# Linear attention with decode steps inside: decode products in another bank, transposes a step later, decode states by VectorE

### Which function is being tuned?

```python
def _gla_chunk_step(S, inp):                 # prompt
    q, k, v, lg = inp
    Bc = jnp.cumsum(lg, axis=-2)
    ...
    o = (jnp.einsum('bhcd,bhde->bhce', q * jnp.exp(Bc), S)
         + jnp.einsum('bhij,bhje->bhie', attn, v))
    bl = Bc[:, :, -1]
    S = (S * jnp.exp(bl)[..., None]
         + jnp.einsum('bhcd,bhce->bhde', k * jnp.exp(bl[:, :, None] - Bc), v))
    return S, o

def _gla_recurrent(q, k, v, lg, s0):         # decode
    def step(S, inp):
        qt, kt, vt, lt = inp
        S = S * jnp.exp(lt)[..., None] + jnp.einsum('bhk,bhv->bhkv', kt, vt)
        return S, jnp.einsum('bhk,bhkv->bhv', qt, S)
...
    o_b = rmsnorm(o_b, onorm_b) * jax.nn.silu(rb.astype(f32).reshape(bsz, t, HB, DVB))
```

### What was edited?

- TensorE's decode products (`decq`) are written to bank 0 (the gate rows' bank) and not to bank 1. They wait for ScalarE's read of the gate rows in place of VectorE's second `gtmp`. The waits of the other users of banks 0 and 1 follow.
- The transposes of the prompt's outputs (`oTb`) and their copy by ScalarE move from the end of a step to the start of the next.
- The new decode state is computed by VectorE in one fused multiply and add for each of 4 heads, behind the second `gtmp`. GpSimd's two operations on each state are gone.

```diff
--- before.py
+++ after.py
@@ -1629,7 +1629,7 @@
         b_z, b_ez, b_lt, b_sf, b_bl, b_eS, b_eB, b_khT, b_kT, b_kh, b_qt, b_at, b_atm = (sem(x) for x in "b_z b_ez b_lt b_sf b_bl b_eS b_eB b_khT b_kT b_kh b_qt b_at b_atm".split())
         b_o, b_kv, b_S, b_Sbb, b_ss, b_ol, b_or, b_on, b_ot, b_oT = (sem(x) for x in "b_o b_kv b_S b_Sbb b_ss b_ol b_or b_on b_ot b_oT".split())
         ld_G, st_G = [sem("ld_G%d" % i) for i in range(2)], [sem("st_G%d" % i) for i in range(2)]
-        b_vb, b_tm, b_Sg, b_Sn, b_qs, b_od, b_gq, b_fi, b_pf = (sem(x) for x in "b_vb b_tm b_Sg b_Sn b_qs b_od b_gq b_fi b_pf".split())
+        b_vb, b_tm, b_Sn, b_qs, b_od, b_gq, b_fi, b_pf = (sem(x) for x in "b_vb b_tm b_Sn b_qs b_od b_gq b_fi b_pf".split())
         f_p, f_e, f_w, f_l, f_s, f_o, v_a, v_d = (sem(x) for x in "f_p f_e f_w f_l f_s f_o v_a v_d".split())
 
 
@@ -1680,7 +1680,7 @@
             for b in range(16):
                 s = b % 2
                 if b >= 2:
-                    sp.wait_ge(b_Sg, b - 1)
+                    sp.wait_ge(b_Sn, b - 1)
                     sp.wait_ge(b_qs, b - 1)
                 sp.dma_start(out=Sg[s][:, :, :], in_=I["sg"][b].rearrange("h k v -> k h v")).then_inc(ld_G[s], 16)
                 if b >= 1:
@@ -1694,29 +1694,21 @@
         def pool_gla():
             pool.memset(Sb[:, :, :].rearrange("p h c -> p (h c)"), 0.0)
             pool.memset(Sbb[:, :, :].rearrange("p h c -> p (h c)"), 0.0).then_inc(b_zero, 1)
-            gd = gdec[:, :].rearrange("p (h b) -> p h b", h=4)
-            pool.wait_ge(b_ad, 3)
             for b in range(16):
-                s = b % 2
                 if b == 8:
                     pool.wait_ge(f_p, fill_no[("g", 19)] + 1)
                     pool.dma_start(out=wa[:, :, :], in_=I["w_a_out"].rearrange("(k p) n -> p k n", p=128)).then_inc(ld_wa, 16)
                 if b == 15:
                     pool.wait_ge(f_p, fill_no[("v", 16, 1)] + 1)
                     pool.dma_start(out=wga[:, :, :], in_=w_in_blk(GA, 1024)).then_inc(ld_wga, 16)
-                pool.wait_ge(ld_G[s], 16 * (b // 2 + 1))
-                if b >= 2:
-                    pool.wait_ge(st_G[s], 16 * (b // 2))
-                pool.tensor_tensor(out=Sgn[s][:, :, :], in0=Sg[s][:, :, :], in1=bc(gd[:, :, b], 256), op=ALU.mult).then_inc(b_Sg, 1)
-                pool.wait_ge(b_tm, 2 * b + 2)
-                pool.wait_ge(b_Sg, b + 1)
-                pool.tensor_tensor(out=Sgn[s][:, :, :], in0=Sgn[s][:, :, :], in1=gtmp[:, :, :], op=ALU.add).then_inc(b_Sn, 1)
 
 
         def pe_z(t):
             c0, n = TILES[t]
             if t:
                 pe.wait_ge(b_ez, t)
+            if t >= 4:
+                pe.wait_ge(b_od, t - 3)
             mm(PB[0][0:n, 0:512], lrbT[0:17, c0:c0 + n], wgk[0:17, :]).then_inc(b_z, 1)
 
         def pe_sums(t):
@@ -1733,7 +1725,7 @@
             n = TILES[t][1]
             pe.wait_ge(b_khT, t + 1)
             if t >= 3:
-                pe.wait_ge(b_od, t - 2)
+                pe.wait_ge(b_tm, 2 * (t - 2))
             for h in range(4):
                 i = tr(pbf(1)[0:n, h * 128:(h + 1) * 128], khT[:, h, 0:n], ident_b[:, :])
             i.then_inc(b_kT, 1)
@@ -1788,8 +1780,6 @@
                 pe.wait_ge(b_kh, min(b + 3, 17))
             else:
                 pe.wait_ge(b_tm, 2 * b + 1)
-            if b and half == 0:
-                pe.wait_ge(b_od, b)
             if b == 0:
                 pe.wait_ge(v_a, 1)
                 pe.wait_ge(v_d, 1)
@@ -1797,13 +1787,13 @@
 
         def pe_decq(b):
             s = b % 2
-            pe.wait_ge(b_tm, 2 * b + 2)
+            pe.wait_ge(b_ez, min(b + 4, 17))
             pe.wait_ge(ld_G[s], 16 * (b // 2 + 1))
             if b == 0:
                 pe.wait_ge(b_gq, 1)
             for h in range(4):
                 for half in range(2):
-                    i = mm(PB[1][:, 2 * h + half:2 * h + half + 1], Sg[s][:, h, half * 128:(half + 1) * 128], gq[:, h, b:b + 1])
+                    i = mm(PB[0][:, 2 * h + half:2 * h + half + 1], Sg[s][:, h, half * 128:(half + 1) * 128], gq[:, h, b:b + 1])
             i.then_inc(b_qs, 1)
 
         def pe_fill(f):
@@ -1845,6 +1835,8 @@
                     pe_fill(("v", 17, 0))
                     pe_fill(("v", 17, 1))
                     continue
+                if R >= 1:
+                    pe_oTb(R - 1)
                 if prep:
                     pe_sums(Q)
                     pe_fill(("v", Q, 0))
@@ -1869,10 +1861,10 @@
                 if dec:
                     pe_decv(b, 1)
                 pe_gate(step, 2)
-                if rec:
-                    pe_oTb(R)
                 if dec:
                     pe_decq(b)
+            pe_oTb(16)
+            pe.wait_ge(b_tm, 32)
             pe.wait_ge(b_fi, 1)
             pe.wait_ge(b_od, 16)
             mm(PB[0][:, 0:64], ones_f[:, :], gfin[:, 0, 0:64])
@@ -1952,7 +1944,7 @@
 
         def act_decq(b):
             act.wait_ge(b_qs, b + 1)
-            af(odecb[:, :, b], PB[1][:, 0:8], AF.Copy).then_inc(b_od, 1)
+            af(odecb[:, :, b], PB[0][:, 0:8], AF.Copy).then_inc(b_od, 1)
 
         def act_v(t):
             n = TILES[t][1]
@@ -1993,6 +1985,8 @@
                     act_lt(0)
                     act_v(17)
                     continue
+                if R >= 1:
+                    act_oTb(R - 1)
                 if prep:
                     act_sums(Q)
                     act_v(Q)
@@ -2007,10 +2001,9 @@
                     act_Sbb(R)
                 act_gate_at(step, 1)
                 act_gate_at(step, 2)
-                if rec:
-                    act_oTb(R)
                 if dec:
                     act_decq(b)
+            act_oTb(16)
             act.wait_ge(b_pf, 2)
             af(gfin[:, 1, 0:64], PB[0][:, 0:64], AF.Ln, scale=1.0 / 256, bias=eps_col[:, 0:1]).then_inc(b_ad, 1)
             act.wait_ge(b_ad, 4)
@@ -2069,6 +2062,16 @@
                 dve.wait_ge(b_Sn, b)
             tt(gtmp[:, 2 * half:2 * half + 2, :], PB[1][:, :].rearrange("p (h c) -> p h c", h=2),
                bc(decqb[:, 4 + 2 * half:6 + 2 * half, b], 256), ALU.mult).then_inc(b_tm, 1)
+
+        def dve_dec_state(b):
+            s = b % 2
+            dve.wait_ge(b_tm, 2 * b + 2)
+            dve.wait_ge(ld_G[s], 16 * (b // 2 + 1))
+            if b >= 2:
+                dve.wait_ge(st_G[s], 16 * (b // 2))
+            for h in range(4):
+                i = stt(Sgn[s][:, h, :], Sg[s][:, h, :], gdec[:, 16 * h + b:16 * h + b + 1], gtmp[:, h, :], ALU.mult, ALU.add)
+            i.then_inc(b_Sn, 1)
 
         def dve_v(t):
             n = TILES[t][1]
@@ -2129,6 +2132,7 @@
                 dve_gate_at(step, 1)
                 if dec:
                     dve_decv(b, 1)
+                    dve_dec_state(b)
                 dve_gate_at(step, 2)
             dve_gate_o(rest_units[0] - 1)
 
@@ -2411,7 +2415,7 @@
             af(hT[:, :, TS * t:TS * t + n], pbf(6 + t % 2).rearrange("p (k c) -> p k c", k=8)[:, :, 0:n], AF.Copy).then_inc(n_ev, 1)
 
         def act_mix():
-            act.wait_ge(b_Sg, 16)
+            act.wait_ge(b_Sn, 16)
             for v in range(8):
                 if v >= 2:
                     act.wait_ge(m_da, v - 1)
```

### What does the profiler show before the change?

How to read it: one execution, slowest core, us unless ns; L and a number is a source line. 1 busy time by engine, 2 the same in 40 slices (tenths; PEclk the granted TensorE clock), 3 DMA queues, 4 the chain that set the end, 5 groups by cost and what they waited for, 6 DMA issues and landing times.

```text
span 1643.4 us, 30027 instructions; the slowest of 8 cores (1630.1 to 1643.4 us)
## 1 busy us (share of the span) xinstructions
PE 1476.4 (90%) x9480; PEld 861.3 (52%) x9480; DVE 1006.6 (61%) x1740; ACT 798.3 (49%) x1943; POOL 374.7 (23%) x332
## 2 busy tenths in 40 slices
PE   3889878888883999999889999998999999999997
PEld 2658545555552455555554555554554554554543
DVE  4787658878873467666653233234577665665668
ACT  4685546656662777777754233334431320330335
POOL 2222255545532022322230222123000100100000
PEclk9997789979996988888879999999999999999999
DMA  9500221121107011231169222024923313223114
GB/s 172 155 1 2 43 27 40 28 53 28 40 27 130 18 52 52 72 83 52 52 112 185 77 65 64 26 78 102 271 61 52 45 20 51 28 38 45 27 34 198
DMA packets 94291, 111.31 MB, mean 68 GB/s; under 512 B 6382, under 2 KB 77550, under 8 KB 94070
## 3 DMA queue, kind: packets, MB, share of 16 engines
q0 software_dynamic: 44768, 37.28, 16.4%
q1 hardware_dynamic: 47556, 71.27, 14.0%
q10 hardware_dynamic: 1816, 0.85, 0.2%
HBM read 115.62 MB, written 31.04 MB: 89 GB/s over the span
## 4 chain that ended last, share of the span: by engine, by line
PE 56%; DVE 5%; issue 3%; ACT 2%; DMA 1%; DVEq 0%; POOL 0%; ACTq 0%; POOLq 0%; SPq 0%
PE pb L115 56%; DVE gtmp L124 1%; DMA wsl<-w_ffn_in 1%; DVE onb L132 1%; PE pb L118 1%; ACT L121 1%; DVE obT L124 1%; DVE fw L124 1%; ACT fE L121 0%; DVE cvf L132 0%; ACT jk L121 0%; DVE oaT L124 0%; DVE xr L124 0%; DMA y_p<-preF 0%; ACT sA L121 0%
## 5 line engine op out<-in xcount | busy, mean ns | idle before, releaser
L115 PE MATMUL pb<-hT,wsl 128*128 128x416 bf16 (+3 forms) x2336 | 411.8, 338 | 8.6 <-DVE cv L132 7.0
L115 PEld LDWEIGHTS pb<-hT,wsl 128*128 128x128 bf16 x2336 | 230.8, 101 | 179.1 <-issue 16.2
L121 ACT ACTIVATE preF<-pb 128x416 f32<-128x416 f32 x110 | 56.4, 522 | 277.5 <-PE pb L115 277.5
L115 PE MATMUL pb<-wsl,aT 128*128 128x512 bf16 (+1 forms) x748 | 164.2, 381 | 0.2 <-DVE aT L124 0.2
L124 DVE TENSOR_TENSOR x<-x,pb 128x512 f32<-128x512 f32 (+1 forms) x136 | 93.3, 686 | 56.6 <-PE pb L115 55.1
L115 PEld LDWEIGHTS pb<-wsl,aT 128*128 128x128 bf16 (+1 forms) x748 | 72.5, 98 | 91.1 <-issue 6.3
L132 DVE SCALAR_TENSOR_TENSOR cv<-pb,pq,cv 128x384 f32<-128x384 f32 (+4 forms) x216 | 107.1, 564 | 19.0 <-ACT cv L121 18.9
L124 DVE TENSOR_TENSOR aT<-gu,pb 128x416 bf16<-128x416 bf16 x110 | 62.0, 586 | 89.4 <-PE pb L115 51.0
L132 DVE SCALAR_TENSOR_TENSOR cvf<-preF,pw,cvf 128x2064 f32<-128x2064 f32 x44 | 104.2, 2368 | 4.6
L1713 POOL TENSOR_TENSOR Sgn<-Sgn,gtmp 128x1024 f32<-128x1024 f32 x16 | 37.9, 2371 | 243.8 <-DVE gtmp L124 243.8
L115 PE MATMUL pb<-wv,hT 128*128 128x512 bf16 (+1 forms) x288 | 91.4, 476 | 0.0
(11 more groups left out here) (331 smaller groups left out, 2951.1 us busy)
## 6 DMA issues: line engine op xcount, KB each, us to landing
wsl<-w_ffn_in POOLq DMA_DIRECT2D x22, 512.0 KB, 7.6
xst<-xp SPq DMA_DIRECT2D x16, 512.0 KB, 13.9
Sg<-sg SPq DMA_DIRECT2D x16, 512.0 KB, 4.7
ng_s<-Sgn SPq DMA_DIRECT2D x16, 512.0 KB, 3.2
x1d<-xr SPq DMA_DIRECT2D x16, 512.0 KB, 5.9
x<-x1d SPq DMA_DIRECT2D x16, 512.0 KB, 17.3
xr<-xp SPq DMA_DIRECT2D x15, 512.0 KB, 4.8
y_p<-preF SPq DMA_DIRECT2D x15, 512.0 KB, 2.7
```

The lines of the kernel that those rows point to most:

```text
L115: return pe.matmul(out, lhsT=lhsT, rhs=rhs, start=first, stop=last)
L121: return act.activation(out=out, in_=in_, func=func, **kw)
```

### How long did it take before?

| | before |
|---|---|
| time, median of 3 runs | 1642.48 us (1641.15 to 1788.16) |
| time of the profiled execution | 1645.03 us |
| its span, slowest of 8 cores | 1643.4 us |
| TensorE busy (matmul) | 1476.4 us, 90% |
| VectorE busy | 1006.6 us, 61% |
| ScalarE busy | 798.3 us, 49% |
| GpSimd busy | 374.7 us, 23% |

### What did the forecast say?

TensorE was taken to set the pace in the linear-attention stage, busy for 65.69 of 70 us. From 1642.5 us, 15 us for the wait and 3 us for the clock were subtracted: about 1624 us, range 1606 to 1636 us.

### Faster or slower?

Change in run time: -2.5%.

| | before | after |
|---|---|---|
| time, median | 1642.83 us (4 runs) | 1601.28 us (4 runs, 1601.23 to 1604.72) |
| ratio | | 0.9748, 95% interval 0.9728 to 0.9768 |
| span of the profiled execution, slowest core | 1643.4 us | 1599.7 us |
| spans of the eight cores | 1630.1 to 1643.4 us | 1588.9 to 1599.7 us |
| mean granted clock of the eight cores | 0.932 to 0.940 | 0.954 to 0.957 |

The kernel is 2.5% faster, 41.5 us. The gain lies in the GLA stage, the stretch of the decode steps. The decode steps can be timed by the starts of ScalarE's copies of the decode products. The first twelve of the sixteen copies, that is eleven whole steps, start at 585.27 to 785.89 us before and at 579.95 to 749.88 us after.

What follows compares the result with a forecast made beforehand.

Steps and rivals of the forecast that it cites:

- The wait: Decode steps: TensorE's decode products no longer start 0.94 us late behind VectorE's product; sixteen times that, 15 us gained.
- The clock: First value matmuls behind the decode products, 3.31 against 1.90 us: clock may fall less often; 22 us possible, 3 us counted.
- VectorE: Decode steps: four fused operations add about 1.7 us, about as much returns without GpSimd's overlap; neither ends on the path.
- The order of the transposes: Eight transposes go to the next step, when their input is ready; counted as moved, not added, with no price.
- The way to the other side: Fused operations ahead of the third gate's product hold its bank; VectorE becomes the pace, 27 us against 18, about 1651 us.

### Why was the prediction wrong?

The prediction was 1624 us with a range of 1606 to 1636 us; the time is 1601.28 us, faster than the range.

**The main cause.** More than half of what a decode step gained comes from TensorE's clock. Before, the decode products (sixteen matmuls of one column) shared a bank with VectorE's value product and waited for it, 0.94 us a step, right in front of their own 1.92 us. Behind them the granted clock fell from 2.4 to 1.2 GHz, in each of the eleven steps looked at. With the products in bank 0 there is no such pause, and the granted clock is 1.00 through these steps, against 0.87; TensorE's busy time for the same work fell by 26.2 us, where the steps together became 30.7 us shorter. Four extra matmuls in the pause of the kernel before, which leave the products as late as they were, brought the clock to 1.00, a step from 18.24 to 16.61 us and the kernel from 1642.8 to 1623.9 us. The rest of the way, to 15.45 us a step and 1601.3 us, is the wait itself and the new place of the transposes. A wait put back in front of the products of the changed kernel, 1.39 us long, gave 1640.5 us.

The Trainium skill, "TensorE: Matmul & The Clock Gate", section "What's actually happening", states that full clock is something that recent activity has to earn, with 1.2 and 2.4 GHz as the two levels. The traces agree: in the kernel before, the granted clock is 1.00 up to the pause and 0.50 behind the products that follow it.

**The wait: right, though a little small.** The prediction took 0.94 us times sixteen, 15 us, from the row of the wait. That wait shrank by 9.6 us in eleven steps, which is 14 us in sixteen. Between the kernel with the extra matmuls and the changed one, both at full clock, a step differs by 1.16 us, which would be 19 us in sixteen.

**The clock: the step that failed.** The prediction saw that the value matmuls behind the products ran at the lower level, said that all of 1.4 us a step would be 22 us, and then counted 3 us, "since the products alone keep the array nearly idle for 1.9 us". With the extra matmuls alone the clock was worth 1.63 us a step, 26 us in sixteen, and 19 us for the whole kernel. The reason given was wrong: the products alone do not lower the clock. They still take 1.84 us, and the granted clock is 1.00. The full price was also read from one group of matmuls only, though the sums and whatever else runs at the lower level are slow too (the sums take 1.11 us after, 1.41 to 2.05 us before). TensorE's busy time fell by 2.4 us a step; not all of it reached the time, as the new wait below shows.

**VectorE: half right.** The prediction held that the fused operations cost what the end of the collision with GpSimd gives back, 1.67 us each, and that neither is on the path. That is so: the four operations took 1.67 us, and with the fused states alone, in the kernel before, the time stayed at 1641.8 us. But the prediction looked at the collision that the trace showed, GpSimd's addition against the gate product, and that one cost nothing measurable. The other GpSimd operation, the multiply, fell into an idle stretch of VectorE before. With the decode products no longer held up, VectorE's product ahead of the prompt's state update comes 3.6 us behind the start of GpSimd's work and not 6.2 us; GpSimd's work lasts 4.6 us, so the two meet. With the new bank and order but the states on GpSimd, the kernel took 1627.7 us; with GpSimd's multiply merely started later, 1603.5 us. So taking GpSimd out of the way was worth about 27 us to the change as a whole, which the trace of the kernel before could not show as a wait.

**A new wait that was left out.** TensorE now waits 0.46 us a step for VectorE's update of the prompt's state, 5.1 us in eleven steps. It comes from TensorE being faster, not from the new work on VectorE: with the extra matmuls in the kernel before, and with the states on GpSimd but its multiply later, it is 5.2 and 5.1 us. It takes back some seven of the 38 us that the fall in busy time would be worth in sixteen steps. Fourteen microseconds of wait gained, seven lost and 38 from busy time make 45 us in sixteen steps of the first eleven's kind; 41.5 us were measured.

**The order of the transposes.** The prediction let the transposes ride along as moved work and gave them no price. With them back at the end of the step the kernel took 1606.5 us. The interval overlaps that of the changed kernel, but on all eight cores the decode steps are longer, by 5.6 us at the median. In the twelfth step the transposes then wait 1.30 us in front of the products, and the clock falls.

**The way to the other side,** VectorE as the pace with 1651 us, did not come: VectorE is busy for 135.7 of 169.9 us, and TensorE's waits for it come to 6.8 us in those eleven steps.

### What carries over to other kernels?

Before pricing a wait of TensorE, read the granted clock around it: if the clock falls behind the wait, compare TensorE's busy time for the same work at both levels, for all the work in the slow stretch, and not only the idle time. Take that as an upper bound, since a faster TensorE can run into waits that the slow one hid. Where a pause can't be removed, work put into it may pay, even work that nobody reads; here it gave 19 us. And when a change moves work of one engine forward, lay the other engines' operations over the new step: what two engines did side by side without harm may then meet on the path, and moving one of them by a few microseconds can be worth as much as removing it.

### What did the runs show that was not expected?

- Adding 1.03 us of matmuls to each of sixteen steps made the kernel 19 us faster.
- With a pause of about 1.4 us before the same products, the clock fell in some steps of one run (the first four take 18.3 to 19.3 us) and not in others (17.0 to 17.1 us).
- GpSimd's multiply stretched a VectorE product of 0.69 us to 1.5 us in most steps and 1.99 us in one, though the two had never met in the kernel before.
- Where the transposes stood in the step made no difference in eleven steps and about 5 us in the last four.
